# Asking for the last pair's gate matrices one pair early, in a mixture-of-experts stage of a two-block kernel

### Which function is being tuned?

```python
def hier_moe(u, w_group, b_group, w_router, b_router, w1, w3, w2):
    ...  # two experts and their gates for each of the 528 tokens
    def expert_block(args):
        xe, e = args
        hid = jax.nn.silu(xe @ w1[e]) * (xe @ w3[e])     # w1, w3: 1024 x 512 per expert, f32
        return hid @ w2[e]                               # w2: 512 x 1024 per expert, f32
    yb = lax.map(expert_block, (xb, blk_e)).reshape(p_tot, d)
    out = jnp.zeros((n + 1, d), u.dtype).at[buf_tok].add(yb * buf_w[:, None].astype(yb.dtype))
    return out[:n]
...
h = h + hier_moe(...)
return rmsnorm(h, norm_final_g)[:, N_META:]
```

### What does the change do?

SyncE's order of the last weight transfers is changed. Before: gate 14 (home 0), up 13, down 13, up 14, down 14, then gate 15 (home 0), up 15, down 15. After: gate 15 (home 0), up 13, down 13, then gate 14 (home 1), up 14, down 14, then up 15, down 15. Spilled pairs, if there are any, use home 1 as well. The table of experts gets one more entry, for pair 14, and the two counts on which TensorE waits follow.

```diff
-        EBF, EBI, ... = small(2, SPILL + 1), small(2, SPILL + 1, dt=I32), ...
+        EBF, EBI, ... = small(2, SPILL + 2), small(2, SPILL + 2, dt=I32), ...
...
             for k in range(2):
-                nc.vector.memset(EBF[:, k, 0:1], float(BASE - 1 + BASE * k))
-            then(nc.vector.reduce_sum(EBF[:, 0, 1:SPILL + 1], cmp3, axis=AX))
-            then(nc.vector.tensor_copy(EBF[:, 1, 1:SPILL + 1], EBF[:, 0, 1:SPILL + 1]))
+                for n in range(2):
+                    nc.vector.memset(EBF[:, k, n:n + 1], float(AHEAD + n + BASE * k))
+            then(nc.vector.reduce_sum(EBF[:, 0, 2:SPILL + 2], cmp3, axis=AX))
+            then(nc.vector.tensor_copy(EBF[:, 1, 2:SPILL + 2], EBF[:, 0, 2:SPILL + 2]))
...
-            pair(AHEAD - 1, 0)
-            others(AHEAD, (AHEAD, AHEAD + BASE))
+            def of_pair(n):
+                return [sp.value_load(EBI[0:1, k, ds(n, 1)], min_val=0, max_val=EXPERTS - 1) for k in range(2)]
+
             last = sp.value_load(PAIRS_I[0:1, 1:2], min_val=1, max_val=SPILL + 1)
+            last_experts = of_pair(last)
+            sp.wait_ge(h_one, AHEAD - 1)
+            gate_weights(0, last_experts)
+            others(AHEAD - 1, (AHEAD - 1, AHEAD - 1 + BASE))
             with sp.Fori(0, last) as i:
-                experts = [sp.value_load(EBI[0:1, k, ds(i, 1)], min_val=0, max_val=EXPERTS - 1) for k in range(2)]
-                sp.wait_ge(h_one, i + (BASE - 1))
-                gate_weights(0, experts)
-                others(i + (BASE - 1), experts)
+                experts = of_pair(i)
+                sp.wait_ge(h_one, i + AHEAD)
+                gate_weights(1, experts)
+                others(i + AHEAD, experts)
+            others(last + AHEAD, last_experts)
...
             with pe.Fori(0, rest) as i:
-                w1_w3(i + AHEAD, 0, i * 32 + (16 * AHEAD + 32))
+                w1_w3(i + AHEAD, 1, i * 32 + (16 * AHEAD + 32))
...
-            w1_w3(pe_last, 0, rest * 32 + (16 * AHEAD + 32))
+            w1_w3(pe_last, 0, 16 * AHEAD + 32)
```

More of the change, by code:

```diff
@@ L3168, in program @@
         BT, YT, SECOND = small(PAIRS, dt=I32), small(PAIRS, dt=I32), small(PAIRS)
-        EBF, EBI, PAIRS_F, PAIRS_I = small(2, SPILL + 1), small(2, SPILL + 1, dt=I32), small(2), small(2, dt=I32)
+        EBF, EBI, PAIRS_F, PAIRS_I = small(2, SPILL + 2), small(2, SPILL + 2, dt=I32), small(2), small(2, dt=I32)
         IDX, IDY = small(1, dt=I32), small(1, dt=I32)
```

### What did one profiled run look like?

How to read it: one execution, slowest core, us unless ns; L and a number is a source line. 1 busy time by engine, 2 the same in 40 slices (tenths; PEclk the granted TensorE clock), 3 DMA queues, 4 the chain that set the end, 5 groups by cost and what they waited for, 6 DMA issues and landing times.

```text
span 2374.5 us, 26276 instructions
## 1 busy us (share of the span) xinstructions
PE 2208.1 (93%) x10155; PEld 1504.0 (63%) x10155; DVE 1001.7 (42%) x2012; ACT 445.5 (19%) x837; POOL 102.6 (4%) x136
## 2 busy tenths in 40 slices
PE   8999999999989999999999999999999987777886
PEld 6888888445657888887847886557875432222232
DVE  6454534124776645443532237867541400000014
ACT  2010100145362101000121114551122000000002
POOL 0000000000001000000110000210000000000000
PEclk9999999999999999999999999999999999889898
DMA  4132222311023223232124121001251899999996
GB/s 158 54 107 71 89 82 78 103 36 36 1 90 107 73 71 107 71 111 80 50 72 98 41 80 49 5 16 54 80 185 59 328 426 427 426 427 427 426 385 282
DMA packets 173002, 348.35 MB, mean 147 GB/s; under 512 B 18148, under 2 KB 143204, under 8 KB 152418
## 3 DMA queue, kind: packets, MB, share of 16 engines
q1 hardware_dynamic: 166752, 332.05, 37.7%
q0 software_dynamic: 5536, 12.71, 1.5%
q10 hardware_dynamic: 610, 2.17, 0.2%
HBM read 337.47 MB, written 16.45 MB: 149 GB/s over the span
## 4 chain that ended last, share of the span: by engine, by line
PE 70%; DMA 16%; DVE 6%; issue 3%; ACT 2%; DVEq 1%; SPq 1%; ACTq 0%; POOL 0%; POOLq 0%
PE PS L608 19%; DMA M<-w 11%; PE PS L639 10%; PE PS L3468 7%; PE PS L72 7%; PE PS L2807 5%; DMA M<-w_ffn_up 4%; PE PS L2992 2%; PE PS L388 2%; PE PS L972 2%; PE PS L1546 1%; PE PS L1898 1%; PE PS L942 1%; PE PS L999 1%; DMA M<-expert_rows 1%
## 5 line engine op out<-in xcount | busy, mean ns | idle before, releaser
L608 PE MATMUL PS<-M 128*128 128x256 f32 x2464 | 537.1, 380 | 4.7 <-DMA M<-w_ffn_up 3.3
L608 PEld LDWEIGHTS PS<-M 128*128 128x128 f32 x2464 | 466.5, 190 | 76.0 <-DMA M<-w_ffn_up 10.3
L3468 PE MATMUL PS<-M 128*64 128x512 f32 x1536 | 362.1, 630 | 85.1 <-DMA M<-w 62.0
L3468 PEld LDWEIGHTS PS<-M 128*64 128x64 f32 x1536 | 113.2, 145 | 321.5 <-issue 217.6
L639 PE MATMUL PS<-M 128*128 128x256 f32 x1232 | 268.7, 379 | 4.7 <-DVE M L731 2.5
L639 PEld LDWEIGHTS PS<-M 128*128 128x128 f32 x1232 | 233.6, 190 | 41.5 <-issue 10.2
L3557 DVE TENSOR_TENSOR M<-M,PS 128x512 f32<-128x512 f32 x16 | 11.0, 687 | 411.4 <-PE PS L3468 411.4
L734 DVE TENSOR_TENSOR M<-M,PS 128x256 f32<-128x256 f32 x220 | 92.6, 421 | 200.1 <-PE PS L608 195.7
L72 PE MATMUL PS<-M 128*128 128x264 f32 (+1 forms) x710 | 168.8, 398 | 2.9 <-ACT M L1708 1.3
L72 PEld LDWEIGHTS PS<-M 128*128 128x128 f32 x710 | 133.4, 190 | 33.4 <-issue 6.9
L2807 PE MATMUL PS<-M 128*128 128x264 f32 x616 | 138.8, 387 | 3.3 <-DVE M L2906 1.8
(11 more groups left out here) (413 smaller groups left out, 2309.3 us busy)
## 6 DMA issues: line engine op xcount, KB each, us to landing
M<-w SPq DMA_DIRECT2D x128, 1024.0 KB, 18.5
M<-w SPq DMA_DIRECT2D x32, 2048.0 KB, 23.0
M<-w_ffn_gate SPq DMA_DIRECT2D x22, 1024.0 KB, 5.5
M<-w_ffn_up SPq DMA_DIRECT2D x22, 1024.0 KB, 5.4
M<-w_ffn_down SPq DMA_DIRECT2D x16, 1024.0 KB, 5.0
M<-w_in SPq DMA_DIRECT2D x13, 1024.0 KB, 5.3
M<-w_in SPq DMA_DIRECT2D x25, 512.0 KB, 3.9
M<-w_ffn_down SPq DMA_DIRECT2D x8, 768.0 KB, 4.4
```

What stands on the lines that cost most here:

```text
L608: last = nc.tensor.matmul(PS[:, 3 * half + BANK[p], 0:HALF], lhs[:, a, :], rhs[:, a, :], start=p in FIRST and a == 0, stop=p in LAST and a ...
L3468: last = nc.tensor.matmul(PS[ROWS * k:ROWS * k + ROWS, bank, :], wide[:, a * P + ROWS * k:a * P + ROWS * k + ROWS], weights(k), start=star ...
```

### How fast was the old version?

| what | value |
|---|---|
| median of 3 runs | 2379.25 us (2375.8 to 2381.08) |
| the profiled execution, time | 2376.9 us |
| the profiled execution, span | 2374.5 us |
| PE busy | 2208.1 us (93%) |
| DVE busy | 1001.7 us (42%) |
| hardware-issued transfers (q1) | 332.05 MB, 37.7% of 16 engines' span |
| transfers in 1880 to 2376 us | mean 401 GB/s |

### What did the forecast say?

The prediction took weight traffic to bound the expert stage. Transfers up to 4.2 us sooner, a TensorE cap near 3 us and 1 to 2 us of new waits gave a 1 to 2 us gain: 2377.8 us, range 2373.0 to 2382.0.

### Faster or slower?

Change in run time: +0.29%.

The kernel became slower. The median went from 2376.73 us to 2383.81 us (11 runs each); the ratio is 1.0029, with a 95% interval of 1.0020 to 1.0037.

A forecast was written before the change was run, and what follows sets the result against it.

The forecast's parts named there:

- The DMA engines run dry near 2282 us: Expert stage, pair 13 to 14: 4.2 us of engine time unused; gate 14 fills it, later transfers up to 4.2 us sooner.
- Gate, up and down 14 land each about when TensorE wants it: Pair 14's weights, gate no longer resident: estimated 1 to 2 us of new waits, carried through to the last pair.
- The strongest way to the other side: Pair 14: gate 14 3 us late, TensorE's clock at 0.50, end 2384.5 us; slower by over 0.2% had chance 0.14.
- TensorE has 1.3 us to spare: Last pair: TensorE delivers at about 2350.2, VectorE needs it at about 2351.5; waits after 2319 us return 0.92 and 0.23 us.
- the 3 us at which the prediction put the most that could be gained: End of the stage: TensorE alone was said to cap the gain near 3 us.

### Why was the prediction wrong?

The forecast was a gain of 1 to 2 us, counted from 2379.25 us, the median of the three runs then known (2377.8 us, range 2373.0 to 2382.0). The kernel became 7.1 us slower (2376.73 to 2383.81 us, medians of 11 runs each). The main cause: the change puts the 4 MiB of gate 15, which TensorE needs last, ahead of pair 14's matrices in a queue that is full. So gate 14 lands at 2302.6 us, 6.63 us after TensorE is ready for it, and the waits that TensorE had behind that point before, 1.66 us in all, could win back little.

Three further kernels show it. With gate 15 alone put back behind down 14, the last share of gate 14 landed 9.1 us earlier, relative to the same point of the stage. TensorE still waited 6.00 us for it, but in place of the 5.01 us that it waited for up 13 before the change, and the kernel took 2379.03 us, 1.0008 of the kernel before (0.9998 to 1.0018). With gate 14 asked for early again and gate 15 in gate 14's new place behind down 13, the kernel took 2382.50 us (1.0023, 1.0013 to 1.0032), since now up 14 came late (a wait of 5.17 us). With the last pair's gate matrices moved to the other home and no order changed, it took 2376.76 us (1.0003).

Step by step:

- **The DMA engines run dry near 2282 us, so filling that hole lets all later transfers come up to 4.2 us sooner.** This step failed. The share of 0.42 from 2280 to 2285 us is a mean of 16 engines. It says that most engines were idle, not that a transfer could land sooner, since a matrix has landed only when the slowest engine's share has. That engine delivered its last share of down 13 at 2290.6 us, 5.3 us after up 14 had been asked for. Up to there its last shares came 4.9 us apart for every 2 MiB, and the next came 6.1 us later; by this estimate, which takes the last shares to be one engine's, it lost about 1.2 us, not 4.2. Nor did the hole go away: one of 6.6 us opened a pair later, and the last weight of all landed at 2344.7 us, against 2343.5 us before. The Trainium skill, "DMA: Bandwidth & Descriptors", section "Why a DMA increments its semaphore by 16 and not by 1", states that a transfer's engines finish independently and that only the full count means that all has landed; the trace agrees, with 19.2 us between the first and the last share of gate 14's two transfers.
- **Gate, up and down 14 land each about when TensorE wants it, for 1 to 2 us of new waits.** This is the term that turned the sign. The prediction gave no working for it. The middle share of gate 14 did come at 2291.2 us, 4.8 us before TensorE wanted it at 2296.02 us, but the last one came at 2302.6 us. Measured: 6.63 us of wait, and 2.74 us more for the gate and up products of pair 14 (16.69 against 13.95 us), since the granted clock fell to 0.50 (1.2 of 2.4 GHz) after TensorE had stood idle. Up and down 14 brought no wait of their own. With TensorE kept busy through the wait by matmuls that nothing needs, these two products took 14.02 us and the kernel 2380.74 us.
- **The strongest way to the other side: gate 14 lands 3 us late, the clock falls to 0.50, and the last pair ends 5 us later, at 2384.5 us.** This is what happened, with the lateness twice as large, and the mechanism was named. It had a chance of 0.14, and the prediction names no row that says how late gate 14's last share would be. That 2384.5 us lies close to the measured time is in part luck: it was counted from 2379.25 us, 2.5 us above the later median.
- **TensorE has 1.3 us to spare, and its own waits for weights give back only 0.92 and 0.23 us.** Right in the main: a third wait, of 0.51 us at 2333.64 us, was left out; with it the sum comes to the 3 us at which the prediction put the most that could be gained. After the change TensorE ends last: VectorE waits 6.79 us for it, where it waited 6.48 us for the gathered rows before.

The ledger at the end of TensorE's last down product (2347.21 to 2357.01 us, 9.8 us) adds up to within 0.1 us: wait for gate 14 +6.63, slow clock behind it +2.74, last down product 8.78 us against 7.53 us with its wait, +1.25, a later start of the tail (down 13) +0.68, two waits gone (0.92 and 0.51) -1.43. VectorE then takes up the last pair's rows 8.69 us later (2360.24 against 2351.55 us), and the profiled spans differ by 8.7 us. The rows of the kernel before on which this rests:

```profile
2333.64 3.65 PE L3468 MATMUL PS<-M 128*64 128x512 f32 x16 [0.51 <-DMA M<-w]
...
2338.15 0.75 PE L3489 MATMUL PS<-M 128*128 128x128 f32 x4 [0.86 <-DVE M L3557]
2339.68 3.65 PE L3468 MATMUL PS<-M 128*64 128x512 f32 x16 [0.78 <-DVE M L3561]
...
2351.55 1.22 DVE L3606 TENSOR_TENSOR M<-M,PS 128x1024 f32<-128x1024 f32 x1
```

Not settled: why the last down product lost 1.25 us to the clock. Its granted clock was 0.92 and 0.74 in the two 5 us windows from 2345 us, where before it was 1.00 from 2335 to 2350 us. It took the same 8.78 us with TensorE kept busy earlier and with gate 14 asked for early. In these three executions, of the kernel after and of these two, the gate and up products of the last pair ran as 64 matmuls without a wait; in the three in which short waits for weights split them, the kernel before among them, the clock stayed at 1.00. No run tells why. What makes one engine lag is open, too; the trace's record of the shares doesn't name the engines.

### What carries over to other kernels?

In a stage whose queue is full, a transfer moved forward moves those that it passes back, here by 9.1 us for 4 MiB, nearly its own size: order them by when their consumer needs them, and bring nothing forward that is needed last. A DMA share under 1 is no proof of room; look at when the last engine's share lands, against the next request, before counting a hole as time to be won. When a resident operand becomes one that is fetched just in time, compare the lead from its request to its use with the landing times in that stage: here the lead was 24 us, and the transfer took 30.31 us.

### What did the runs show of the hardware?

- With the queue never empty, the shares of one gate kind (4 MiB) landed over 18 to 19 us and those of half an up or down kind (2 MiB) over 15 to 17 us, the last about 10 us behind the middle one. After a hole in which most engines idled, the spread fell to 7 us for the next half (2289.7 to 2296.7 us), and to 4 us after the later hole (2323.8 to 2327.7 us, up 15 after the change). As these figures read, a hole costs the fast engines and lets the slow one catch up.
- 4 MiB ahead in the queue cost the last share of gate 14 9.1 us, close to the 9.8 us of its size at 427 GB/s, but its first share only 1.1 us: without the 4 MiB there was a hole in the queue from 2250 to 2260 us (shares of 0.87 and 0.64). The Trainium skill, "DMA: Bandwidth & Descriptors", section "Queues, rings and completion order", states that each DMA engine takes its descriptors in the order of the ring; the 9.1 us agree with that.
- The same short pause before the last down product (0.86 and 0.78 us idle around 0.75 us of transposes) was followed by a full clock (1.00) in the kernel before and by a fall to 0.74 in the kernel after.
